# The first expert's token rows: one-hot products on TensorE instead of a gather from DRAM

## The chip, the cores and the metric

The kernel runs on one core of a Trainium2 chip. The metric is the device time of one launch in microseconds. The comparison is between the median of the runs of the kernel before and the median of the runs of the changed kernel.

## What is computed

One inference step of one decoder layer for 544 tokens: 512 of a prompt and 32 samples (8 sequences of 4). After two attention-like branches, a merge and an output projection, the layer ends in a mixture of experts, and the change lies where the one turns into the other. Cut to that part, the reference does this for every token:

```
x1 = x + merged @ w_out
h2 = rms_norm(x1, norm2)
group  = argmax of 4 group logits of h2           # w_route_group, b_route_group
e0, e1 = top 2 of the 8 experts in that group     # w_route_expert, b_route_expert
y  = x1 + sum over k of weight_k * (silu(h2 @ w_exp_gate[e_k]) * (h2 @ w_exp_up[e_k])) @ w_exp_down[e_k]
```

There are 32 experts. D is 1024 and an expert is 512 wide, so each expert has three float32 matrices of 2 MB: gate, up and down. Everything is float32.

## The kernel before, in words

The tail of the kernel is one block with two functions, `attend_and_merge` and `experts`; five engines (TensorE, VectorE, ScalarE, GpSimd, SyncE) run their own written order and wait for one another on semaphores.

**The end of `attend_and_merge`.** The 544 tokens are five tiles, taken in the order (4, 0, 1, 2, 3): tile 4 holds the 32 samples and comes first as p = 0. For each tile TensorE projects with `w_out` (`project`, L2235, and `project_samples`, L2226). VectorE adds the residual (`half`, L2557) and multiplies by the norm's gain into `h2` (L2561). ScalarE squares (L2363), takes the root (L2367) and scales `h2` by it (`scale`, L2373). SyncE stores the normalised tile to `h2_dram` (L2052); ScalarE stores the last one (L2392). Meanwhile TensorE turns the tile (`turn`, L2246) and makes the routing logits (`logits`, L2259: 8 products of 36 columns).

**Routing.** VectorE's `choose` picks two experts per token, as one-hots `oh`. TensorE's `rank` (L2264, L2266) counts how many earlier tokens went to the same expert, VectorE's `place` (L2606 to L2608) reads each token's row in its expert's list out of that, and TensorE's `table` (L2276) turns one-hots of row and expert into a table of 64 slots for each of the 32 experts. After the fifth tile VectorE turns the table into `slots` and `toks` (L2629 to L2632), which give for every slot of every expert the token that stands in it, and raises `toks_ready`. For the last tile nothing is left to project, so TensorE runs `logits(4)`, `rank(4)`, `table(4)` with pauses in which VectorE chooses and places.

**`experts`.** Three sets of weights, `first`, `big` and `second`, hold experts n, n+1 and n+2. `second[0]` is the memory of `h2`. GpSimd gathers the rows of an expert from `h2_dram` into one of three buffers in `xe` (L2762) by an indirect DMA over `toks`. TensorE transposes them (`rows_in`, L2813, 8 transposes), ScalarE copies the result to `xs` (L2884), TensorE runs gate and up (`gate_up`, L2823, 16 products of 512 columns, two at a time in the two halves of the array), ScalarE and VectorE make the hidden rows (L2888, L2926), TensorE transposes these (`hidden`, L2832, copied out by L2930) and runs `down` (L2841). GpSimd scatters the result (L2766). The order on TensorE is `gate_up(n+1)`, `hidden(n)`, `rows_in(n+2)`, `down(n)`.

**What SyncE's queue holds.** SyncE issues all weight loads of the experts, in this order:

```
big[2] of expert 1        after the last projection              (L2055)
second[1] of expert 2     after the four h2 stores have landed   (L2732)
sp.wait_ge(x_in[0], 16)                                          (L2734)
second[0], second[2] of expert 2                                 (L2735)
gate, up of expert 3      after gate_up(0): sp.wait_ge(gu_mm, 2)
down of expert 3          after down(0):    sp.wait_ge(y_mm, 2)
gate, up of expert 4      after gate_up(1)
```

and so on to expert 31 (L2739). The wait on `x_in[0]` stands for "all tokens are in `toks` and `h2` is no longer read": the first gather can only have landed when routing is over.

## Time and profile before

| | us |
|---|---|
| three runs | 1465.64, 1468.82, 1472.03 |
| their median | 1468.82 |
| the profiled execution's own time | 1464.41 |
| its span, first to last instruction | 1462.8 |
| mean granted TensorE clock | 0.918 of full |

The span is cut into stages by what the engines do. Input projections, the recurrent branch, compression and prompt attention fill the first part. The samples' attention and the merge run to about 849 us, the output projection with the routing from 849 to 933 us, and the 32 experts from 933 to 1438 us; the last 20 us add the experts' outputs. Engine rows give the time an engine was at work, and a busy TensorE is not one at its peak. The granted clock has two levels, 1.00 (2.4 GHz) and 0.50 (1.2 GHz). The DMA share says how much of the time the core's 16 DMA engines were moving packets; a share around 1 is a full set, and such rows sometimes read a little over 1.

### The profile page before, as it was taken

Reading aid. Unit: us, or ns where it says so; the run is one execution under the profiler, and the core shown is the slowest. Engines: PE = TensorE matmul, PEld = TensorE weight load, DVE = VectorE, ACT = ScalarE, POOL = GpSimd, SP = SyncE. Lnnn points to the kernel's source line nnn. Section 1 sums busy time; section 2 is a strip of 40 time slices with the busy share of each in tenths; the row PEclk is TensorE's granted clock in tenths of the full one; section 3 lists DMA queues with packets and bytes.
Section 4 is the critical chain, followed back from the end, with each engine's and each line's share of the span. In section 5 each row is a group of like instructions: output and inputs, shape, how many; then the busy total and the mean of one; then the engine's idle time right before and its main releaser. Section 6 shows DMA issues by size and latency. Waiting matters only on the chain. (4 is left out here: it accounts for less than half of the span.)

```text
span 1462.8 us, 26161 instructions
## 1 busy us (share of the span) xinstructions
PE 1224.7 (84%) x10510; PEld 751.4 (51%) x10510; DVE 507.4 (35%) x1103; ACT 270.6 (19%) x567; POOL 209.1 (14%) x239
## 2 busy tenths in 40 slices
PE   6999999798997897971588999699888888788982
PEld 5557876578996675430356855333333333233430
DVE  5232027924766566841453134212111011100113
ACT  2014013301221235640110022111011011100100
POOL 0022000200401431540201000111111111111100
PEclk9999999898999798995699999799999999989997
DMA  7242011153004762335867730699999999999995
GB/s 287 100 144 82 0 57 66 67 123 65 4 4 148 233 190 87 102 101 194 261 216 285 318 134 29 232 370 398 403 408 408 400 407 407 402 403 416 411 411 192
DMA packets 94602, 327.89 MB, mean 224 GB/s; under 512 B 25657, under 2 KB 63210, under 8 KB 80186
## 3 DMA queue, kind: packets, MB, share of 16 engines
q1 hardware_dynamic: 76170, 295.00, 53.6%
q0 software_dynamic: 10224, 22.55, 4.6%
q10 hardware_dynamic: 8096, 8.74, 1.8%
q8 instruction: 84, 1.38, 0.4%
q14 instruction: 28, 0.23, 0.0%
HBM read 309.45 MB, written 28.85 MB: 231 GB/s over the span
## 5 line engine op out<-in xcount | busy, mean ns | idle before, releaser
L2926 DVE TENSOR_TENSOR e_g<-e_g,PS 64x512 f32<-64x512 f32 x32 | 22.1, 690 | 305.4 <-ACT e_g L2888 305.4
L2823 PE MATMUL PS<-first,e_xs 128*64 128x512 f32 x352 | 88.7, 662 | 19.0 <-DMA first<-in_w_exp_up 18.3
L2823 PE MATMUL PS<-big,e_xs 128*64 128x512 f32 x352 | 84.6, 636 | 18.4 <-DMA big<-in_w_exp_up 17.6
L2823 PE MATMUL PS<-second,e_xs 128*64 128x512 f32 x320 | 78.6, 648 | 20.2 <-DMA second<-in_w_exp_up 20.2
L1032 PE MATMUL PS<-scr 128*128 128x272 f32 x352 | 84.3, 403 | 9.0 <-DMA scr<-in_w_gates 7.9
L2762 POOL DMA_INDIRECT xe<-scratch_h_dram,toks x32 | 30.4, 949 | 356.3 <-PE PS L2813 271.6
L1032 PEld LDWEIGHTS PS<-scr 128*128 128x128 f32 x352 | 68.6, 196 | 24.0 <-DMA scr<-in_w_gates 8.0
L318 PE MATMUL PS<-scr,p_w 128*128 128x272 f32 (+2 forms) x320 | 73.9, 393 | 0.0
L329 PE MATMUL PS<-p_w,scr 128*128 128x512 f32 (+1 forms) x192 | 71.0, 529 | 2.4 <-ACT p_ev L378 2.4
L2888 ACT ACTIVATE e_g<-PS 64x512 f32<-64x512 f32 x32 | 18.9, 591 | 286.9 <-PE PS L2823 286.9
L2823 PEld LDWEIGHTS PS<-first,e_xs 128*64 128x64 f32 x352 | 30.1, 152 | 76.4 <-issue 75.4
L2095 PE MATMUL PS<-big,xe 128*128 128x272 f32 x256 | 63.3, 403 | 6.2 <-DMA xe<-in_w_branch 2.9
L2823 PEld LDWEIGHTS PS<-big,e_xs 128*64 128x64 f32 x352 | 29.2, 146 | 71.8 <-issue 71.0
L318 PEld LDWEIGHTS PS<-scr,p_w 128*128 128x128 f32 (+2 forms) x320 | 58.0, 182 | 15.7 <-issue 1.0
L2934 DVE COPY e_ye<-PS 64x512 f32<-64x512 f32 x32 | 21.8, 683 | 126.3 <-PE PS L2841 126.3
L2823 PEld LDWEIGHTS PS<-second,e_xs 128*64 128x64 f32 x320 | 26.8, 149 | 70.9 <-issue 70.8
L2095 PEld LDWEIGHTS PS<-big,xe 128*128 128x128 f32 x256 | 49.2, 194 | 19.7 <-DMA xe<-in_w_branch 3.0
L1482 PE MATMUL PS<-sorted,hold 64*64 64x254 f32 x1024 | 57.8, 383 | 1.6 <-DVE sorted L1606 1.6
L2235 PE MATMUL PS<-second,big 128*128 128x512 f32 x128 | 59.1, 601 | 0.0
L2766 POOL DMA_INDIRECT scratch_y_dram<-e_ye,slots x32 | 29.9, 934 | 173.1 <-DVE e_ye L2934 165.0
L329 PEld LDWEIGHTS PS<-p_w,scr 128*128 128x128 f32 x192 | 36.2, 190 | 35.7 <-issue 30.1
L1482 PEld LDWEIGHTS PS<-sorted,hold 64*64 64x64 f32 x1024 | 39.0, 137 | 18.9 <-DVE sorted L1606 2.1
(572 smaller groups left out, 2091.9 us busy)
## 6 DMA issues: line engine op xcount, KB each, us to landing
first<-in_w_exp_gate SPq DMA_DIRECT2D x11, 2048.0 KB, 29.0
first<-in_w_exp_up SPq DMA_DIRECT2D x11, 2048.0 KB
first<-in_w_exp_down SPq DMA_DIRECT2D x11, 2048.0 KB, 24.7
big<-in_w_exp_gate SPq DMA_DIRECT2D x11, 2048.0 KB, 28.2
big<-in_w_exp_up SPq DMA_DIRECT2D x11, 2048.0 KB
big<-in_w_exp_down SPq DMA_DIRECT2D x11, 2048.0 KB, 23.9
second<-in_w_exp_up SPq DMA_DIRECT2D x10, 2048.0 KB, 33.0
second<-in_w_exp_gate SPq DMA_DIRECT2D x10, 2048.0 KB, 28.6
```

The lines of the kernel that those rows point to most:

```text
L318: last = nc.tensor.matmul(out[:, n], w[:, s % NW, c, a:a + m], src[:, c, n * TH:n * TH + TH], start=(c == 0), stop=(c == KC - 1))
L329: last = nc.tensor.matmul(out, hT[:, c, a * P:a * P + m], w[:, s % NW, c, 0:b], start=(c == 0), stop=(c == KC - 1))
L1032: last = M(gate_ps(u)[:, n], wgate[:, u % 2, c, :], hT[:, c, n * TH:n * TH + TH], start=(c == 0), stop=(c == KC - 1))
L1482: last = M(out, w1[half[g], kv, l, :], rhs, start=(l == 0), stop=(l == 31))
L2095: last = M(product_ps(u)[:, k], wb[:, v % NWB, k, c, :], oT[:, k, c, ns], start=(c == 0), stop=(c == 3))
L2235: last = M(PS[0:rows[i], 512 * (n % 2):512 * (n % 2) + 512], mT[:, c, i * P:i * P + rows[i]], wo[hf][:, c, :], start=(c == 0), stop=(c == ...
L2762: pool.indirect_dma_start(xe[:, b, :], None, io["h2_dram"], bass.IndirectOffsetOnAxis(ap=rows, axis=0), bounds_check=T - 1, oob_is_err=Fal ...
L2766: pool.indirect_dma_start(io["y2_dram"], bass.IndirectOffsetOnAxis(ap=rows, axis=0), ye[:, b, :], None, bounds_check=2 * T - 1, oob_is_err ...
L2823: last = M(ps, xs[:, b, c, :], w[s][m][:, c * DE:c * DE + DE], start=(c == 0), stop=(c == KC - 1))
L2888: A(g[:, b, :], psG, ACT.Silu).then_inc(silu_out, 1)
L2926: V.tensor_tensor(g[:, b, :], g[:, b, :], psU, ALU.mult).then_inc(h_out, 1)
L2934: V.tensor_copy(ye[:, b, 0:DE], psY[0]).then_inc(y_out, 1)
```

## The change

The first expert's rows are no longer gathered. While they are still on the chip, each tile of normalised rows is the stationary operand of 8 products whose moving operand is a one-hot matrix `hot0` (tokens of the tile by 64 slots of expert 0). Their sum over the five tiles is the transposed rows of expert 0, in the bank of PSUM where `rows_in(0)` left them before.

- VectorE gets three short instructions per tile (`first_rows`): the token's slot if it chose expert 0, compared with 0..63 for both choices, and the two added. For tiles 0 to 3 of the order they stand behind the signal `hot_ready`; for the last tile they stand ahead of `is_row` and of that signal.
- TensorE gets `first_rows(p)`. All five stand behind `logits(4)`: 0 and 1 ahead of `rank(4)`, 2 ahead of `table(4)`, 3 and 4 behind it. A product of the identity with zeroed memory opens the accumulation.
- The samples' normalised rows move from `h2[:, 0]` to `xe[0:32, 0:1024]`, so that tile p = 4 doesn't overwrite them; VectorE's wait for their store goes, a wait for the zeroing of `xe` comes.
- GpSimd starts with the gather of expert 1. SyncE's wait on `x_in[0]` becomes a wait on `x_mm`, the last of the added products. The counts of arrivals for the buffers are adapted.

```diff
+        hot0, slot0 = t("m_hot0", [P, 5, CAP]), t("m_slot0", [P, 2])
+        pair0 = t("m_pair0", [P, 2, CAP])
+        h2_samples = xe[0:TSM, 0:D]
+        def normed(p):
+            return h2_samples if p == 0 else h2[:, p % 4]
...
+            def first_rows(p):
+                i = order[p]
+                pe.wait_ge(h2_ready, p + 1)
+                pe.wait_ge(hot0_ready, p + 1)
+                if p == 0:
+                    pe.wait_ge(xe_zeroed, 1)
+                    M(PS[:, 0:KC * CAP], cst["ident"][0:TSM, :], xe[0:TSM, D:D + KC * CAP], start=True, stop=False)
+                for c in range(KC):
+                    last = M(PS[:, c * CAP:c * CAP + CAP], normed(p)[0:rows[i], c:D:KC], hot0[0:rows[i], i, :],
+                             start=False, stop=(p == 4 and c == KC - 1))
+                if p == 4:
+                    last.then_inc(routed["x_mm"], 1)
...
             turn(4, 1)
             logits(4)
+            first_rows(0)
+            first_rows(1)
             rank(4)
+            first_rows(2)
             table(4)
+            first_rows(3)
+            first_rows(4)
...
-                V.tensor_tensor(h2[0:TSM, 0], x1[0:TSM, 4, :], n2[0:TSM, :], ALU.mult).then_inc(xn_ready, 2)
+                dve.wait_ge(xe_zeroed, 1)
+                V.tensor_tensor(h2_samples, x1[0:TSM, 4, :], n2[0:TSM, :], ALU.mult).then_inc(xn_ready, 2)
...
-                if p == 4:
-                    dve.wait_ge(first_stored, 16)
...
+            def first_rows(p):
+                i = order[p]
+                link(V.scalar_tensor_tensor(out=slot0[:], in0=ef[:, i], scalar=float(4 * T), in1=rr[:, i], op0=ALU.mult, op1=ALU.add))
+                link(V.tensor_tensor(pair0[:], cst["iota_c"][:, 0:CAP].unsqueeze(1).to_broadcast([P, 2, CAP]),
+                                     slot0[:].unsqueeze(2).to_broadcast([P, 2, CAP]), ALU.is_equal))
+                link(V.tensor_tensor(hot0[:, i], pair0[:, 0], pair0[:, 1], ALU.add))
+                dve.sem_inc(hot0_ready, 1)
...
                 link(V.reduce_sum(rr[:, i], t2[:], AX_X))
+                if p == 4:
+                    first_rows(p)
                 link(V.tensor_tensor(is_row[:], cst["iota_c"].unsqueeze(1).to_broadcast([P, 2, 2 * CAP]),
                                      rr[:, i].unsqueeze(2).to_broadcast([P, 2, 2 * CAP]), ALU.is_equal))
                 dve.sem_inc(hot_ready, 1)
+                if p < 4:
+                    first_rows(p)
...
-            sp.wait_ge(x_in[0], 16)
+            sp.wait_ge(x_mm, 1)
...
-            for n in range(NX):
+            for n in range(1, NX):
                 gather(n, toks[:, n:n + 1])
...
-            rows_in(0, 0, 16)
             gate_up(0, 0, 0, 16)
```

TensorE at the end of routing, before. `second1` and `second2` are the two halves of `w_out`, `m_ohs` and `m_cum` the operands of `rank`, `m_is_row` that of `table`; x8 counts products, each of which the profile shows as two instructions.

```order
L2259 MATMUL PS<-m_wr,cst 128x36 x8
L2264 MATMUL PS<-m_ohs,cst 128x32
L2266 MATMUL PS<-m_cum,cst 128x32
L2276 MATMUL PS<-m_hot,m_is_row 64x16 x4
L2804 UNCONDITIONAL_BRANCH
L2813 MATMUL PS<-cst,xe 128x64 x8
L2823 MATMUL PS<-first,e_xs 64x512 x16
```

The same place in the changed kernel; `m_hot0` is the new one-hot, `xe` and `second0` hold the normalised rows.

```order
L2268 MATMUL PS<-m_wr,cst 128x36 x8
L2295 MATMUL PS<-xe,cst 128x512
L2297 MATMUL PS<-m_hot0,xe 128x64 x8
L2297 MATMUL PS<-m_hot0,second0 128x64 x8
L2273 MATMUL PS<-m_ohs,cst 128x32
L2275 MATMUL PS<-m_cum,cst 128x32
L2297 MATMUL PS<-m_hot0,second0 128x64 x8
L2285 MATMUL PS<-m_hot0,m_is_row 64x16 x4
L2297 MATMUL PS<-m_hot0,second0 128x64 x16
L2846 UNCONDITIONAL_BRANCH
L2865 MATMUL PS<-first,e_xs 64x512 x16
```

The 8 transposes of `rows_in(0)` are gone from between routing and the first gate and up; 41 products came in three places ahead of it.

VectorE for the last tile, before, from the read of the rank to the table of tokens:

```order
L2606 TENSOR_TENSOR m_t2<-m_oh,PS 128x64
L2607 TENSOR_REDUCE cst<-m_t2 128x2
L2608 TENSOR_TENSOR m_is_row<-cst 128x256
L2627 COPY cst<-m_cum 128x32
L2629 TENSOR_SCALAR m_empty<-PS 64x32
```

and in the changed kernel:

```order
L2640 TENSOR_TENSOR m_t2<-m_oh,PS 128x64
L2641 TENSOR_REDUCE cst<-m_t2 128x2
L2631 SCALAR_TENSOR_TENSOR m_slot0<-cst 128x2
L2632 TENSOR_TENSOR m_pair0<-cst,m_slot0 128x128
L2634 TENSOR_TENSOR m_hot0<-m_pair0 128x64
L2644 TENSOR_TENSOR m_is_row<-cst 128x256
L2665 COPY cst<-m_cum 128x32
L2667 TENSOR_SCALAR m_empty<-PS 64x32
```

Three instructions came between the token's row and `is_row`, on which `table(4)` waits.

## Rows read from the trace of the kernel before

**Rows 1.** Table by stretch: from:to and length, busy of five engines, clock, DMA share, GB/s.

```profile
941.00:952.00 11.00, 10.31 (x41) 3.43 (x39) 0.00 (x0) 1.88 (x2) 0.94 (x1) 0.71 0.96 349
952.00:965.00 13.00, 11.93 (x64) 5.42 (x66) 1.80 (x3) 2.38 (x4) 1.87 (x2) 1.00 0.98 379
965.00:967.00 2.00, 2.00 (x12) 0.60 (x10) 0.59 (x1) 0.59 (x1) 0.00 (x0) 1.00 0.15 49
980.00:1300.00 320.00, 266.94 (x1236) 107.24 (x1234) 44.83 (x94) 35.65 (x60) 38.73 (x41) 0.93 1.01 404
```

**Rows 2.** Waits of SyncE's queue: who, for whom, us in total, times, longest.

```profile
SPq L2735 <- DMA xe<-scratch_h_dram,toks: 8.9, 1, 8.9
```

**Rows 3.** Timeline of SyncE's queue: start us, length us, line, transfer.

```profile
931.36 0.33 SPq L2732 DMA_DIRECT2D second<-in_w_exp_up  x1
940.56 0.33 SPq L2735 DMA_DIRECT2D second<-in_w_exp_gate  x1
...
966.40 0.33 SPq L2739 DMA_DIRECT2D first<-in_w_exp_down  x1
```

**Rows 4.** Timeline of all engines, routing's end to the first down; brackets: idle before.

```profile
923.28 1.93 PE L2259 MATMUL PS<-m_wr,cst 128*128 128x36 f32 x16
...
928.78 0.63 PE L2264 MATMUL PS<-m_ohs,cst 128*128 128x32 f32 x2 [3.57 <-DVEq L2596]
...
929.23 0.61 PE L2266 MATMUL PS<-m_cum,cst 128*128 128x32 f32 x2
...
929.96 0.22 DVE L2606 TENSOR_TENSOR m_t<-m_oh,PS 128x64 f32<-128x64 f32 x1 [0.29 <-PE PS L2266]
...
930.47 0.42 DVE L2608 TENSOR_TENSOR m_is_row<-cst 128x256 f32<-128x256 f32 x1
931.00 1.03 PE L2276 MATMUL PS<-m_hot,m_is_row 128*64 128x16 f32 x8 [1.16 <-DVEq L2610]
...
932.59 0.17 DVE L2632 TENSOR_SCALAR toks<-slots 64x32 int32<-64x32 int32 x1
...
933.79 1.02 POOL L2762 DMA_INDIRECT xe<-scratch_h_dram,toks  x1 [83.78 <-DVEq L2633]
...
940.68 1.12 PE L2813 MATMUL PS<-cst,xe 64*128 64x64 f32 x8 [8.65 <-DMA xe<-scratch_h_dram,toks]
...
942.49 9.50 PE L2823 MATMUL PS<-first,e_xs 128*64 128x512 f32 x32 [0.69 <-ACT e_xs L2884]
...
951.92 1.09 PE L2813 MATMUL PS<-cst,xe 64*128 64x64 f32 x8
...
953.70 7.09 PE L2823 MATMUL PS<-big,e_xs 128*64 128x512 f32 x32 [0.69 <-ACT e_xs L2884]
...
962.68 3.65 PE L2841 MATMUL PS<-first,big 128*64 128x512 f32 x16 [0.39 <-DVE big L2930]
```

**Rows 5.** Timeline of TensorE while it projects: a projection, and one tile's logits.

```profile
857.08 3.70 PE L2235 MATMUL PS<-second,big 128*128 128x512 f32 x8
...
908.87 1.87 PE L2259 MATMUL PS<-m_wr,cst 128*128 128x36 f32 x16
910.58 4.97 PE L2235 MATMUL PS<-second,big 128*128 128x512 f32 x11
```

**Rows 6.** The gathers' line, all 32: time from issue to landing, us.

```profile
DMA to landing us min/median/max: 3.4/8.8/10.6
```

**Rows 7.** Table by stretch, as in rows 1, for the granted clock.

```profile
343.00:469.00 126.00, 120.53 (x3768) 116.48 (x3766) 85.61 (x214) 30.67 (x85) 27.05 (x20) 1.00 0.14 38
323.00:327.50 4.50, 4.50 (x142) 4.50 (x139) 4.06 (x7) 0.00 (x0) 0.00 (x0) 0.85 1.39 155
927.00:931.00 4.00, 1.06 (x4) 0.93 (x5) 3.07 (x15) 1.28 (x1) 0.00 (x0) 0.50 0.73 305
```

**Rows 8.** Groups by form, TensorE, 343 to 469 us: busy us, mean ns; idle before.

```profile
L1145 PE MATMUL PS<-z,r_sp 64*64 64x32 f32 x416 | 23.7, 219 | 0.0
```

**Rows 9.** Timeline of TensorE from 318 to 334 us: start us, length us.

```profile
323.16 4.45 PE L1100 MATMUL PS<-r_AR,r_E 64*64 64x8 f32 x128
```

More of the change, by code:

```diff
@@ L2051, in _ @@
                 sp.wait_ge(h2_ready, p + 1)
[L2052 removed]
+                sp.dma_start(io["h2_dram"][i * P:i * P + rows[i], :], normed(p)[0:rows[i]]
                              ).then_inc(h2_stored if p else first_stored, 16)
@@ L2372, in scale @@
                 act.wait_ge(xn_ready, 2 * p + 2)
-                A(h2[0:r, p % 4], h2[0:r, p % 4], ACT.Copy, scale=ss[0:r, p:p + 1]).then_inc(h2_ready, 1)
+                A(normed(p)[0:r], normed(p)[0:r], ACT.Copy, scale=ss[0:r, p:p + 1]).then_inc(h2_ready, 1)
             square(0, 0)
@@ L2854, in _ @@
                 if n + 2 < NE:
-                    rows_in(n + 2, (n + 2) % NX, 16 * ((n + 2) // NX + 1))
+                    rows_in(n + 2, (n + 2) % NX, arrivals_of(n + 2))
                 if n >= LAST:
@@ L2870, in overflow @@
                 n = j + NE
-                rows_in(n, 0, 16 * j + (16 * ((NE - 1) // NX + 1) + 16))
+                rows_in(n, 0, 16 * j + (16 * ((NE - 1) // NX) + 16))
                 gate_up(n, 0, 0, 16 * j + (last0 + 16))
@@ L3031, in tail @@
     w_in = [[sem(f"w_in{s}_{m}") for m in range(3)] for s in range(3)]
-    routed = {k: sem("t_" + k) for k in ("toks_ready", "h2_stored", "first_stored")}
+    routed = {k: sem("t_" + k) for k in ("toks_ready", "h2_stored", "first_stored", "x_mm")}
     with nc.Block() as block:
```

6 lines of the change are left out of this document (4 added, 2 removed).

## Prediction

> **What bounds the kernel now.** I read the trace from the last long stage backwards. The table by stretch comes first: through the experts the DMA engines are full (980 to 1300 us: share 1.01, 404 GB/s [rows 1]), while TensorE is busy 267 of 320 us. So from about 967 us on the time is bytes of weights divided by bandwidth, and a change at the head of the experts can shorten the run only by making that full stretch begin, or be fed, earlier. The question is where the DMA engines stood still before it.
>
> Second, the issues and waits of SyncE's queue. The load of expert 2's up matrix goes out at 931.36 us; then SyncE waits 8.9 us for the first gather and issues the other two at 940.56 [rows 2, 3]. After that it waits for `gate_up(0)` and at last, until 966.40 [rows 3], for `down(0)`. The share is 0.96 and 0.98 from 941 to 965 us, but 0.15 from 965 to 967 [rows 1]: the queue had run dry before `down(0)` released the next loads. From then on it is full.
>
> Third, the timeline of all engines from routing's end to `down(0)`, the chain that set 966.40 [rows 4]. The last logits start at 923.28; TensorE idles 3.57 us until `rank(4)` at 928.78; `table(4)` runs at 931.00; `toks` is ready at 932.76; the gather is issued at 933.79 and its rows are used at 940.68, after 8.65 us of idle TensorE; gate and up begin at 942.49, take 9.43 us instead of the next expert's 7.1, and `down(0)` runs from 962.68 to 966.33. The granted clock explains the 9.43: it is 0.50 from 927 us [rows 7] and for the first half of that stretch (0.71 as the mean of 941 to 952 [rows 1]).
>
> **The change part by part.**
>
> *Pace of the added products.* An added product has a stationary operand of 128 columns and 64 moving ones. The nearest row is the logits: eight products, sixteen instructions, stationary 128x128, 36 moving columns; they start at 908.87 and the next work starts at 910.58 [rows 5], so 0.107 us an instruction and 1.71 us for eight products. 64 columns are still fewer than what fills that time: 512 moving columns take 3.70 / 8 = 0.46 us [rows 5], so 64 take an eighth, 0.06. I take 1.71 us per tile at full clock. At the low level the nearest rows are `rank(4)`: its second product starts 0.45 us after its first [rows 4], 0.22 us an instruction, 3.6 us for eight products.
>
> The samples' tile has 32 rows. Nothing in the rows shows a stationary operand of 32 rows and 128 columns; the lower end is a quarter of the above, 0.43 us, the upper end the same 1.71. I take 1.71, since the transposes of `rows_in`, with 64 rows and 128 columns, need 1.12 / 8 = 0.14 us each [rows 4], no less than the 128-row ones. In the Trainium skill, "TensorE: Matmul & The Clock Gate", section "LDWEIGHTS (loading the stationary operand)", a weight load goes by its columns and not by its rows; by that page 1.71 stands, and by the share of rows `x_mm` would come 1.3 us earlier.
>
> *The chain at full clock.* The logits issue until 923.28 + 1.71 = 925.0. The opening product (512 columns, two instructions) takes 0.9, to 925.9. Tiles 0 and 1 take 3.4, to 929.3. `rank(4)` could start at 928.78, so it comes 0.5 later, but at full clock its 1.06 us (928.78 to 929.84) shrink to about 0.5: VectorE reads the rank at about 929.9, as before. VectorE then has three more instructions before `is_row`; the one of 128x64 elements took 0.22 and the one of 128x256 0.42 [rows 4], so about 0.22 + 0.30 + 0.22 plus starts, 0.8 us. `hot0` of the last tile is ready at 931.2, `is_row` at 931.7. Tile 2 runs from 929.8 to 931.5, `table(4)` to 932.4 (0.6 at full clock against 1.03), tiles 3 and 4 take 3.4 more: `x_mm` at 935.9. The copy by ScalarE stays (0.69 between transposes and gate [rows 4]), so gate and up start at 936.6 instead of 942.49: **5.9 us earlier**. `toks` comes 0.3 us later, at 933.1, since the 0.8 us on VectorE are half paid back by the faster table.
>
> *The clock.* If TensorE no longer pauses, the 9.43 us become 7.1: `gate_up(0)` ends at 943.7 instead of 951.92. That is 8.2 us earlier, and the chain behind it (951.92 to 966.33, 14.4 us) gives `down(0)` at 958.1.
>
> *What DVE's other insertions and the moved samples cost.* For tiles 0 to 3 the 0.8 us stand behind `hot_ready` and ahead of a `half` or `stats` that waits for TensorE or ScalarE; TensorE's order before `logits(4)` is unchanged, and it never waits there for VectorE's `place` except through `table`, which has its signal already. Nothing. If that cover were gone, four times 0.8 us. The wait on `xe_zeroed` is for GpSimd's memset, which starts when the merge ends, ahead of the samples' projection: nothing. ScalarE's `scale` and both h2 stores keep their places: nothing.
>
> *The gather of expert 1.* It becomes the first one, issued about 934.2 us and needed when `gate_up(0)` ends at 943.7. Gathers landed 3.4 to 10.6 us after issue, median 8.8 [rows 6]: 937.6 to 944.8. At worst 1.1 us late; I take nothing. The Trainium skill, "DMA: Bandwidth & Descriptors", section "Anatomy of one DMA", puts a gpsimd-path DMA at 2.0 us and its bytes at 436 GB/s. By that page the removed gather was worth under 3 us; the trace shows 933.79 to 940.68, so the row decides, and the page would change only the wait for this second gather, to none.
>
> *Where the sum is capped.* TensorE's chain would give 8.2 us, but the DMA engines must still carry the same weights. From about 932 us the loads ahead of `down(0)`'s are five matrices of 2 MB, 10.5 MB, and about 0.7 MB of gathers. In the changed kernel they never lack an issue: up at 931.36, gate and down of expert 2 at 936 (up still running), gate and up of expert 3 at 943.8, down of expert 3 at 958.4. So 11.1 MB at the rate of a busy stretch: 379 GB/s (952 to 965 [rows 1]) gives 29.3 us, end at 961.3; 404 GB/s gives 27.5 and 959.5; 349 (941 to 952) gives 31.8 and 963.8. Before, the same point was reached at 967.0 (issue 966.40 and the start of its packets). The gain is 967.0 minus these: 5.7, 7.5 and 3.2 us. I take the row nearest in kind and place, 379, and round to **5.5 us**, less than TensorE's 8.2, which is therefore not fully used.
>
> *Sum.* 1464.4 (the profiled execution's own time) minus 5.5 is 1458.9. The median of the runs shown is 4.4 above that execution, so for a median of runs: 1468.8 - 5.5 = **1463.3 us**, 0.4% less.
>
> **The rivals.**
>
> *The clock falls under the added stream (slower).* The added products move 64 columns in the time that 256 would take at full pace. Against a fall: from 343 to 469 us TensorE worked through 3768 narrow products, with 32 columns the commonest form, at clock 1.00 throughout [rows 7, 8]. For it: 128 back-to-back products of 8 columns from 323.16 on, with no pause, lost the clock before 327.5 (mean 0.85) [rows 7, 9], and the change puts 16-column products and the 36-column logits into the same stretch. If the level drops where it did before, at 927, the rest of tile 0 and tile 1 end near 931.9, the rank is read at 933.0, `table(4)` stands behind a slow tile 2 and starts at 936.4, tiles 3 and 4 end at 944.7 and gate starts 3 us later than before, still slow. `toks` is 5 us late as well. The full DMA stretch begins 3 us later: 1467.4 for the execution, **1471.8** for the median. It decides at 0.18 us an instruction: above it the 80 instructions reach past 942.49. To be slower by over 0.5% it would need 4.3 us more, 0.05 us more on each of the 80.
>
> *The clock falls late, or gather 1 is late.* A drop after `rank(4)` costs tiles 3 and 4 some 2 us and leaves gate and up at 9.4: `down(0)` near 962.8, gain 3 us: **1465.8**.
>
> *The cap is higher than I say.* If the loads run at 404 GB/s from the start, TensorE's chain and the DMA engines meet at 959 to 959.5 and the gain is 7.5 us or a little more: **1461.3**.
>
> *The change does nothing.* The wait on the first gather goes and SyncE waits as long on `x_mm`: that needs `x_mm` at 940.5, a mixture of the two clock cases; 1468.8. The next row of the timeline that would then be late is `x_mm` itself.
>
> **How the numbers follow.** Forecast, capped by the DMA engines: 0.56. Cap higher: 0.16. Clock or gather late: 0.12. Nothing: 0.05. Clock falls early: 0.11. The runs before spread by 3 us either side of their median, so each case is blurred by some 2 us. The range reaches from the upper cap less that blur, 1458.5, to the slow-clock case with part of it, 1470.5. About 0.5%, 7.3 us, is what a measurement of this kernel can tell from no change; the line is at 1461.5. The high cap crosses it in half its cases and more, the forecast in one of four: faster 0.27. The slow-clock case crosses 1476.2 only with its extra price: slower 0.04. The rest, 0.69, lies within.
>
> **What would show it.** Right: granted clock 1.00 from 923 to 937 us; added products at 0.107 us an instruction; SyncE's gate of expert 2 near 936 instead of 940.56; gate and up in 7.1 us; DMA share near 1 through 958 to 967, with no row like the 0.15. Wrong: clock 0.50 before `table(4)`; a share well below 1 between the second up load and gate; TensorE waiting on gather 1; or a gain above 8 us, which would mean that the full stretch isn't bound by bytes.

## The result, and the profile after

| | us |
|---|---|
| forecast, and its range | 1463.3, 1458.5 to 1470.5 |
| changed kernel, median of 15 runs | 1473.74 (1470.76 to 1478.36) |
| kernel before, median of 15 runs beside them | 1468.82 (1464.61 to 1472.37) |
| ratio, 95% interval | 1.0033, 1.0019 to 1.0047 |
| profiled execution after, and its span | 1474.34, 1472.7 |

The change made the kernel 0.3% slower where 0.4% faster was forecast, and the time lies above the range.

The trace of the changed kernel answers [rows 1] with this table by stretch (length, busy time and instructions of five engines, granted clock, DMA share, GB/s):

```profile
925.90:929.30 3.40, 3.40 (x24) 2.99 (x23) 1.42 (x9) 2.36 (x5) 0.00 (x0) 1.00 0.89 323
929.40:949.80 20.40, 20.40 (x90) 20.13 (x89) 4.68 (x24) 1.70 (x4) 1.99 (x2) 0.50 0.49 184
...
990.00:1300.00 310.00, 258.45 (x1195) 105.00 (x1191) 43.49 (x92) 34.43 (x58) 35.83 (x38) 0.92 1.01 405
```

The experts' full stretch reads as before: 1.01 and 405 GB/s against 404. The second row is the news. For 20.4 us TensorE never pauses and has 0.50 of its clock, while the DMA engines are half idle (0.49): they wait for SyncE, and SyncE waits for the added products. Its row answers to [rows 2]: 15.0 us instead of 8.9.

```profile
SPq L2777 <- PE PS L2297: 15.0, 1, 15.0
```

The timeline of the changed kernel, all engines, answers to [rows 4]; line 2297 is the added product:

```profile
925.99 1.93 PE L2268 MATMUL PS<-m_wr,cst 128*128 128x36 f32 x16
...
927.85 1.12 PE L2295 MATMUL PS<-xe,cst 32*128 32x512 f32 x2
...
928.81 3.83 PE L2297 MATMUL PS<-m_hot,xe 32*128 32x64 f32 x16
...
932.57 4.07 PE L2297 MATMUL PS<-m_hot,second 128*128 128x64 f32 x16
...
936.43 0.58 PE L2273 MATMUL PS<-m_ohs,cst 128*128 128x32 f32 x2
...
937.25 4.03 PE L2297 MATMUL PS<-m_hot,second 128*128 128x64 f32 x16
937.55 0.22 DVE L2640 TENSOR_TENSOR m_t<-m_oh,PS 128x64 f32<-128x64 f32 x1 [5.21 <-PE PS L2275]
...
941.21 1.04 PE L2285 MATMUL PS<-m_hot,m_is_row 128*64 128x16 f32 x8
942.17 7.88 PE L2297 MATMUL PS<-m_hot,second 128*128 128x64 f32 x32
...
942.80 0.17 DVE L2670 TENSOR_SCALAR toks<-slots 64x32 int32<-64x32 int32 x1
...
950.08 0.33 SPq L2777 DMA_DIRECT2D second<-in_w_exp_gate  x1
...
950.74 10.00 PE L2865 MATMUL PS<-first,e_xs 128*64 128x512 f32 x32 [0.69 <-ACT e_xs L2925]
```

Its weight loads as groups (PEld; busy us, mean ns of one), 925 to 951 us:

```profile
L2297 PEld LDWEIGHTS PS<-m_hot,second 128*128 128x128 f32 x64 | 15.5, 335 | 0.2
L2297 PEld LDWEIGHTS PS<-m_hot,xe 32*128 32x128 f32 x16 | 4.0, 328 | 0.4 <-issue 0.2
L2268 PEld LDWEIGHTS PS<-m_wr,cst 128*128 128x128 f32 x16 | 1.9, 191 | 0.0
```

A tile's 16 instructions take 3.8 to 4.0 us, not 1.71. Two tiles therefore outlast the pause of 3.57 us, the rank product starts 10.4 us behind the logits' start instead of 5.5, and VectorE stands idle 5.21 us for it. TensorE does not pause between the logits and the last added product, so all five tiles lie on its way to the first gate and up.

The stages before the projections vary by a few microseconds between executions (the last logits start at 923.28 before, 925.99 after); from the first projection to the last logits' start both traces take 74.0 us. So from here on I count from that start. "Rank read" is VectorE's first read of the last rank, "toks" the end of the instruction that writes `toks`, "gate starts" and "it takes" are the first expert's gate and up on TensorE. "Rest" is from the end of `down(0)` to the end of the trace:

| us behind the last logits' start | rank read | toks | gate starts | it takes | `down(0)` ends | rest |
|---|---|---|---|---|---|---|
| before | 6.7 | 9.5 | 19.2 | 9.50 | 43.1 | 496.5 |
| after | 11.6 | 17.0 | 24.8 | 10.00 | 49.1 | 497.6 |

The head became 6.0 us longer and the rest 1.1. These two traces differ by 7.2 us, the medians by 4.9: the profiled execution of the kernel before lies 4.4 us below its median, so a trace says where the time went, and the medians how much.

### The profile page after: what moved, and what is told of

The parts are those of the page before. It is cut to its first block and busy times, and to the rows that moved or that the text cites. A ratio compares the mean times of both kernels' runs of the same rounds, so it can differ in the third digit from the quotient of the medians.

```text
span 1472.7 us, 26329 instructions
## 1 busy us (share of the span) xinstructions
PE 1248.1 (85%) x10584; PEld 771.5 (52%) x10584; DVE 510.4 (35%) x1118; ACT 270.5 (18%) x567; POOL 206.8 (14%) x238
## 3 DMA queue, kind: packets, MB, share of 16 engines
q1 hardware_dynamic: 76170, 295.00, 53.1%
## 5 line engine op out<-in xcount | busy, mean ns | idle before, releaser
L2929 ACT ACTIVATE e_g<-PS 64x512 f32<-64x512 f32 x32 | 18.9, 591 | 286.8 <-PE PS L2865 286.8
L2104 PEld LDWEIGHTS PS<-big,xe 128*128 128x128 f32 x256 | 49.1, 194 | 20.0 <-DMA xe<-in_w_branch 3.0
L2808 POOL DMA_INDIRECT scratch_y_dram<-e_ye,slots x32 | 29.8, 931 | 177.1 <-DVE e_ye L2975 169.1
```

What stands on the lines that cost most here:

```text
L2104: last = M(product_ps(u)[:, k], wb[:, v % NWB, k, c, :], oT[:, k, c, ns], start=(c == 0), stop=(c == 3))
L2808: pool.indirect_dma_start(io["y2_dram"], bass.IndirectOffsetOnAxis(ap=rows, axis=0), ye[:, b, :], None, bounds_check=2 * T - 1, oob_is_err ...
L2929: A(g[:, b, :], psG, ACT.Silu).then_inc(silu_out, 1)
```

## The experiments

My first theory was the clock: it fell under the narrow stream of the added products and made them slow, and with the clock held the change would give what I forecast. The rival was that these products are slow at any clock. Twelve kernels followed (the letters in the quoted expectations are each run's own). Lines shown with a start time are of a run's timeline of TensorE, lines with from:to of its table by stretch, unless another view is named. In the unit of the table above, with the time of each beside the kernel before on the same chip:

| | rank read | toks | gate starts | takes | `down(0)` ends | rest | median, ratio (95%) |
|---|---|---|---|---|---|---|---|
| e1_fill | 9.4 | 13.2 | 29.8 | 7.09 | 51.3 | 495.3 | 1477.71, 1.0065 (1.0040 to 1.0091) |
| e2_wide | 18.8 | 27.7 | 40.4 | 8.86 | 63.6 | 496.3 | 1488.92, 1.0136 (1.0110 to 1.0161) |
| e3_late | 6.7 | 10.4 | 29.8 | 8.97 | 53.1 | 495.4 | 1478.85, 1.0072 (1.0048 to 1.0097) |
| e4_swap | 11.5 | 16.9 | 18.3 | 10.04 | 42.7 | 497.2 | 1467.63, 0.9994 (0.9976 to 1.0012) |
| e5_fit | 6.4 | 8.8 | 20.0 | 9.23 | 43.6 | 495.7 | 1466.09, 1.0001 (0.9980 to 1.0021) |
| e6_pair | 6.4 | 10.4 | 11.8 | 9.97 | 36.1 | 499.3 | 1461.23, 0.9965 (0.9947 to 0.9983) |
| e7_loads | 6.4 | 11.3 | 12.7 | 9.71 | 42.1 | 495.1 | 1465.76, 0.9993 (0.9975 to 1.0011) |
| e8_early | 6.7 | 10.4 | 14.4 | 9.43 | 38.2 | 496.6 | 1479.15, 1.0087 (1.0057 to 1.0116) |
| e9_strides | 6.7 | 10.4 | 14.4 | 9.68 | 38.4 | 496.5 | 1479.24, one run |
| e10_contiguous | 9.9 | 15.0 | 21.9 | 9.94 | 46.2 | 497.3 | 1471.79, 1.0027 (1.0007 to 1.0048) |
| e11_clock_alone | 6.4 | 8.8 | 19.4 | 7.09 | 40.9 | 496.3 | 1464.53, 0.9986 (0.9969 to 1.0003) |
| e12_pair_held | 6.4 | 10.4 | 11.8 | 7.09 | 37.8 | 496.2 | 1462.82, 0.9970 (0.9956 to 0.9984) |

The kernels before beside them had medians of 1468.64 (e1 to e4), 1466.55 (e5 to e8) and 1468.83 (e9 to e12).

### The kernel before, with its pauses filled (e1_fill)

```diff
+            def fill(n):
+                for _ in range(n):
+                    M(PS[:, 2048:2560], cst["ident"], x1[:, 0, 0:512], start=True, stop=True)
...
             logits(4)
+            fill(8)
             rank(4)
+            fill(3)
             table(4)
+            fill(18)
```

> The kernel before, with nothing changed but 29 products of 512 columns whose result nobody reads, put into TensorE's pauses at the end of routing: 8 behind logits(4), 3 behind rank(4), 18 behind table(4). Theory A (the granted clock is what the head of the experts pays for): the clock stays at 1.00 from the logits to the first gate and up, which then take 7.1 us instead of 9.4, and table(4) 0.6 instead of 1.0; the first down ends 2.5 to 3 us sooner and the run is about 2.7 us shorter. Rival B (the clock does not matter there, since transfers bound the head): gate and up get shorter but the first expert loads and the end of the run stay where they were, 0 +/- 1 us.

The clock stayed at 1.00 and gate and up took 7.09 us. But the run was 0.65% slower, by my own slip: a product is two instructions of 0.44 us, so 0.89 and not 0.44, and 18 of them reached far past the gather.

```profile
939.69 15.72 PE L2308 MATMUL PS<-x,cst 128*128 128x512 f32 x36
...
957.12 7.09 PE L2831 MATMUL PS<-first,e_xs 128*64 128x512 f32 x32 [0.69 <-ACT e_xs L2892]
```

What follows: products of 512 columns in the pauses keep the clock at this place. What that is worth stayed open until e11_clock_alone.

### The changed kernel with wide products among the narrow (e2_wide)

```diff
+                    if c % 4 == 3 and not (p == 4 and c == KC - 1):
+                        M(PS[:, 2048:2560], cst["ident"], x1[:, 0, 0:512], start=True, stop=True)
```

> The changed kernel with nine more products of 512 columns whose result nobody reads, two in the eight products of each tile (one in the last). Theory A (the added products are slow because TensorE's clock fell under a stream of 64-column products): the clock holds 1.00, an added product's instruction takes 0.107 us instead of 0.245, the gate of expert 0 begins 17 to 18 us after the last logits begin (24.8 in the changed kernel, 19.2 before) and takes 7.1 us; the run is 8 us shorter than the changed kernel although it does more work, some 3 us shorter than before. Rival C (the stationary operand, read with a stride of 8 elements, loads slowly by itself): the clock is 1.00, the instructions stay near 0.24, the gate begins 28 us after the logits and the run is 1 to 3 us longer than the changed kernel.

The clock fell all the same, 3.1 us behind the logits' start (929.57). By then none of the wide ones had run:

```profile
931.17 2.07 PE L2300 MATMUL PS<-x,cst 128*128 128x512 f32 x2
```

So the run does not show whether they could have kept the clock. What it shows is that a wide product after every fourth narrow one did not bring it back: it stayed at 0.50 until 970.5, 3.6 us into gate and up, and a wide product took 1.8 to 2.0 us. This kernel never reached the state that it was made for, and says nothing on which theory holds.

### All forty products behind the table (e3_late)

```diff
             logits(4)
-            first_rows(0)
-            first_rows(1)
             rank(4)
-            first_rows(2)
             table(4)
-            first_rows(3)
-            first_rows(4)
+            for p in range(5):
+                first_rows(p)
```

> The changed kernel with all 40 products of the first expert's rows behind table(4); only the opening product stays ahead of rank(4). Theory A: the clock falls all the same, so the products take 19.6 us and start 9 us after the last logits begin; toks is ready as early as in the kernel before (9.5 us after the logits instead of 17.0), the gate begins about 29 us after them (24.8 in the changed kernel) and the run is some 4 us longer than the changed kernel. Rival D (what costs is that rank(4) and table(4) stand behind slow products): with routing undisturbed the gate begins no later than in the kernel before, 19 us, and the run is no longer than before.

The rank was read and `toks` was ready 6.7 and 10.4 us behind the logits' start, near the 6.7 and 9.5 of before, so the place of the products sets these two. But the gate came at 29.8, 5 us later than in the changed kernel, since no product stood in a pause any more. Having rank and `toks` on time gave nothing back; the time that TensorE needs for the products is what counts:

```profile
934.70 4.07 PE L2294 MATMUL PS<-m_hot,xe 32*128 32x64 f32 x16
938.70 15.49 PE L2294 MATMUL PS<-m_hot,second 128*128 128x64 f32 x64
```

### Operands exchanged (e4_swap), and in two halves of the array (e6_pair)

Here the one-hot is the stationary operand, 64 columns of it, and the rows stream in their natural order; ScalarE and VectorE copy the sum to `xe` and `rows_in(0)` transposes it. Tiles 0 to 3 stand behind the logits, tile 4 behind `rank(4)`.

```diff
-                for c in range(KC):
-                    last = M(PS[:, c * CAP:c * CAP + CAP], normed(p)[0:rows[i], c:D:KC], hot0[0:rows[i], i, :],
-                             start=False, stop=(p == 4 and c == KC - 1))
+                for hf in range(2):
+                    last = M(PS[0:CAP, 512 * hf:512 * hf + 512], hot0[0:rows[i], i, :],
+                             normed(p)[0:rows[i], 512 * hf:512 * hf + 512], start=(p == 0), stop=(p == 4))
```

> The first expert's rows by the same one-hot products with the operands exchanged: hot0 (64 columns) is stationary, the normalised rows move, two products of 512 columns a tile. The sum is the 64 rows themselves, copied to xe by ScalarE and VectorE in halves and then transposed by rows_in(0) as a gathered expert. Tiles 0 to 3 of the order stand ahead of rank(4), the last ahead of table(4). Theory A: wide products keep the clock at 1.00; a tile takes 0.9 us; the gate begins 11 to 12 us after the last logits (19.2 before) and takes 7.1 us, TensorE's chain reaches the first down 9 to 10 us sooner, and the run is 5 to 6 us shorter than before, since the loads then bound the head. If the loads do not bound it (rival E), it is 9 us shorter. If the removed gather was worth nothing because SyncE's loads come no earlier (rival B), 0 to 1 us.

The same slip as in e1_fill: a tile is 1.9 us and not 0.9. Four of them took 8.9 us (928.50 to 937.35), with the clock at 0.50 from 930.4 to 933.9, and delayed the rank as much as in the changed kernel (11.5). The gate still came 0.9 us earlier than before, and the time was that of before. The next kernel differs in where the second half's sum lies, partitions 64 to 127, and in the copy that reads it there; so the two products of a tile use different columns of the array.

```diff
-                    last = M(PS[0:CAP, 512 * hf:512 * hf + 512], hot0[0:rows[i], i, :],
+                    last = M(PS[CAP * hf:CAP * hf + CAP, 512 * hf:512 * hf + 512], hot0[0:rows[i], i, :],
...
-            V.tensor_copy(xe[0:CAP, 512:D], PS[0:CAP, 512:D]).then_inc(routed["x_rows"], 1)
+            V.tensor_copy(xe[0:CAP, 512:D], PS[CAP:2 * CAP, 512:D]).then_inc(routed["x_rows"], 1)
```

> The exchanged operands again, but the two products of a tile go to the two column halves of the array, as gate and up do: PSUM rows 0 to 63 for the left half of the row, 64 to 127 for the right half. A tile should take 0.9 us instead of 1.8, so that four tiles fit the 3.6 us pause ahead of rank(4). Theory A: the rank is read at 6.7 us after the logits' start again (11.45 in the run with exchanged operands), the gate starts at 11.5 to 12 and takes 7.1 (clock held) to 10 (fallen), the first down ends at 33.5 to 36.5. Rival E (what follows the first down costs a constant 495.3 to 497.6 us, as in the six traces so far): the run is 7 to 9 us shorter than before. Rival F (the loads bound the head from there on, as the prediction had it): it is 5.5 us shorter at most and the stretch behind the first down grows by 2 to 4 us.

```profile
925.61 1.07 PE L2294 MATMUL PS<-xe,m_hot 32*64 32x512 f32 x4
926.62 2.79 PE L2294 MATMUL PS<-second,m_hot 128*64 128x512 f32 x12
929.34 0.41 PE L2273 MATMUL PS<-m_ohs,cst 128*128 128x32 f32 x2
...
935.56 9.97 PE L2869 MATMUL PS<-first,e_xs 128*64 128x512 f32 x32 [0.80 <-ACT e_xs L2930]
```

Now a tile takes 0.93 us, four of them fit the pause, and the gate starts 7.4 us earlier than before. Ratio 0.9965 (0.9947 to 0.9983): the change's idea works, with another product. Two things were left. Gate and up ran at half clock (9.97), and of the 6.9 us by which `down(0)` ended earlier, 2.8 came back as a longer rest (499.3), as the expectation's rival F had it. By stretch, around the end of `down(0)` at 959.88 us:

```profile
958.00:962.00 4.00, 4.00 (x22) 1.43 (x20) 0.68 (x1) 0.59 (x1) 0.54 (x1) 1.00 1.04 429
```

The hole of [rows 1], 0.15 at 965 to 967, is gone: at the same place in the chain the DMA engines never run dry. An earlier TensorE has less and less to give there.

### Fills of the right length (e5_fit)

As e1_fill with 4, 1 and 8 products.

> The kernel before with the pauses filled as in the run with 29 products, but sized by what a product of 512 columns took there (0.89 us, two instructions of 0.44): 4 behind logits(4), 1 behind rank(4), 8 behind table(4). Counted from the start of the last logits, in the kernel before the rank is read at 6.7 us, the gate of expert 0 starts at 19.2 and takes 9.5, the first down ends at 43.0. Theory A (clock): same starts, the gate takes 7.1, the first down ends at 40.4 and the run is 2.6 us shorter, 0.2%. Rival B (transfers bound the head): no change at the end of the run.

The gather landed 0.8 us later in this execution, the fill ran out at 941.8, TensorE idled 3.04 us, and the clock fell at 944.16, ahead of gate and up (9.23 us). Inconclusive; 3 products were missing.

### e6_pair with loads issued earlier (e7_loads)

```diff
             sp.dma_start(X[2], expert_matrix(io, 2, 1)).then_inc(w_in[1][2], 16)
+            for m in (1, 2):
+                sp.dma_start(second[m][:], expert_matrix(io, m, 2)).then_inc(w_in[2][m], 16)
...
-            sp.dma_start(w[2][1], expert_matrix(io, 1, 2)).then_inc(w_in[2][1], 16)
...
-            for m in (0, 2):
-                sp.dma_start(w[2][m], expert_matrix(io, m, 2)).then_inc(w_in[2][m], 16)
+            sp.dma_start(w[2][0], expert_matrix(io, 0, 2)).then_inc(w_in[2][0], 16)
```

> The same, with expert 2's up and down loads issued right behind the last projection (their memory held w_out), 9 and 14 us earlier; only its gate load waits for the last added product. If bytes bound the head (rival F) this gains 2 to 4 us over the run with column halves; if the first down binds (rival E) it gains nothing, 0 +/- 1 us, and may lose 1 us where the h2 stores and the gathers of experts 1 and 2 share the engines with these loads.

A new wait took the gain. The two loads now went out ahead of the last store of normalised rows; GpSimd waited for such a store (that the loads delayed it is inferred, from their place alone), and expert 1's gather was late in turn. The timelines of GpSimd and TensorE:

```profile
936.23 1.03 POOL L2808 DMA_INDIRECT xe<-scratch_h_dram,toks  x1 [88.29 <-DMA scratch_h_dram<-second]
```
```profile
946.61 1.11 PE L2859 MATMUL PS<-cst,xe 64*128 64x64 f32 x8 [2.98 <-DMA xe<-scratch_h_dram,toks]
948.41 9.29 PE L2869 MATMUL PS<-big,e_xs 128*64 128x512 f32 x32 [0.69 <-ACT e_xs L2930]
```

In the pause of 2.98 us the clock fell once more (946.07), and the second gate and up took 9.29 us instead of 7.09. The profiled execution, 1460.02, is 5.7 us below this kernel's median; from the logits' start to the end it is 1.7 us longer than e6_pair's, where the medians differ by 4.5. So the trace shows a loss, and not all of it.

### The products where the clock is full (e8_early)

Tiles 0, 1 and 2 stand among the projections, 3 and 4 behind the logits and the table.

```diff
                 project(i, 0, range(4, 8))
+                first_rows(q - 2)
...
             logits(4)
-            first_rows(0)
-            first_rows(1)
+            first_rows(3)
             rank(4)
-            first_rows(2)
             table(4)
-            first_rows(3)
             first_rows(4)
```

> The changed kernel with the added products of tiles 0, 1 and 2 of the order among the projections, tile 3 behind logits(4) and only the last tile behind table(4); the sum stands in another PSUM bank. Theory A: among the projections the clock is 1.00 and an added instruction takes 0.107 us (0.245 in the changed kernel): three tiles and the opening product cost 6 us ahead of the last logits; behind them the gate starts at 13 to 15 us and the first down ends at 37 to 39, so the run is within 2 us of the kernel before. Rival C (strided loads of the stationary operand are slow at any clock): 0.2 us an instruction among the projections, 11 us ahead of the logits, the run 5 us longer than before.

This decided against the clock as the cause of the slow products (rival C of the expectation). From 911.30 to 915.00 the granted clock was 1.00, and a tile took 3.6 us there:

```profile
911.37 3.79 PE L2297 MATMUL PS<-m_hot,second 128*128 128x64 f32 x16
```

The groups of weight loads (PEld) of this kernel, 905 to 945 us, busy us and mean ns of one:

```profile
L2244 PEld LDWEIGHTS PS<-second,big 128*128 128x128 f32 x58 | 10.3, 191 | 9.1 <-issue 9.1
L2297 PEld LDWEIGHTS PS<-m_hot,second 128*128 128x128 f32 x32 | 7.9, 333 | 0.7 <-issue 0.5
L2268 PEld LDWEIGHTS PS<-m_wr,cst 128*128 128x128 f32 x32 | 3.9, 192 | 1.0 <-issue 1.0
```

Three loads of one shape and one type, and only that of the added products takes 333 ns. What sets it apart in the code is `c:D:KC`: its columns are every 8th element. The gate came 14.4 us behind the logits, but the run was 12.6 us longer than before (1.0087), where rival C had said 5. The last logits start 90.7 us behind the first projection instead of 74.0, 16.7 us later. The three tiles and the opening product are 12.0 of these; another 1.7 are the samples' projection, which ran partly at the low level (0.68 from 854.8 to 860.1) as it did in e1_fill, e2_wide and e3_late. And tile 0 lost the clock among the projections: it fell at 889.6 and came back at 896.4, and the projections behind the tile took 6.39 us instead of 3.65.

```profile
887.19 3.83 PE L2297 MATMUL PS<-m_hot,xe 32*128 32x64 f32 x16
890.96 6.39 PE L2244 MATMUL PS<-second,big 128*128 128x512 f32 x8
```
```profile
890.00:896.00 6.00, 6.00 (x11) 3.03 (x11) 0.00 (x0) 0.00 (x0) 0.00 (x0) 0.50 0.00 0
```

Tiles 1 and 2, of 128 rows, stood between projections in the same way and kept 1.00; tile 0 has 32 rows. The same came in e9_strides (0.50 from 890.6 to 897.4). Why the clock fell there and not in the other two stays open.

### The spacing of the stationary operand (e9_strides)

In e8_early, tile by tile another spacing: every 4th element for tile 0, neighbours for 1, every 2nd for 2, every 8th for 3 and 4.

```diff
+                st = (4, 1, 2, 8, 8)[p]
                 for c in range(KC):
+                    at = c // st * st * P + c % st
-                    last = M(PS[:, 3072 + c * CAP:3072 + c * CAP + CAP], normed(p)[0:rows[i], c:D:KC], hot0[0:rows[i], i, :],
+                    last = M(PS[:, 3072 + c * CAP:3072 + c * CAP + CAP], normed(p)[0:rows[i], at:at // (st * P) * st * P + st * P:st], hot0[0:rows[i], i, :],
```

> The kernel that puts tiles 0, 1 and 2 among the projections, where the clock stays at 1.00, with the columns of each product's stationary operand taken at another spacing: every 4th for the tile of 32 rows (0), neighbouring ones for tile 1, every 2nd for tile 2, every 8th as before for tiles 3 and 4. So the first expert gets its rows with features in another order, and the output is another one; the number, shape and place of the products stay. Theory A (the spacing in memory of the stationary operand sets the pace): 16 instructions of tile 1 take 1.7 to 1.9 us with weight loads of 190 ns, as the logits' do, tile 3's 3.6 with loads of 333 ns; tiles 0 and 2 lie between, by how far apart the elements may be. Theory B (the form of the product does it, 128 loaded columns against 64 streamed ones, or the small operand): all tiles take 3.6 us and 333 ns a load whatever the spacing. The time itself says nothing here; only the rows by tile do.

```profile
887.84 3.76 PE L2299 MATMUL PS<-m_hot,xe 32*128 32x64 f32 x16
...
912.15 1.89 PE L2299 MATMUL PS<-m_hot,second 128*128 128x64 f32 x16
...
931.55 1.99 PE L2299 MATMUL PS<-m_hot,second 128*128 128x64 f32 x16
...
944.38 4.05 PE L2299 MATMUL PS<-m_hot,second 128*128 128x64 f32 x16
```

| spacing, floats | tile, us | mean of a load, ns |
|---|---|---|
| 1 | 1.89 | 192 |
| 2 | 1.99 | 196 |
| 4 (32 rows) | 3.76, the last 1.0 at 0.50 | 322 (323 for the 12 loads at 1.00) |
| 8 | 4.05, partly at 0.50 (3.79 at 1.00 in e8_early) | 334 |

The spacing in memory, theory A of this run, is shown: same products, same shape, same place, 1.9 us with neighbours. The step lies between every 2nd and every 4th float. The spacing of 4 was tried on the tile of 32 rows alone; at a spacing of 8 the rows made no difference (328 ns for 32, 335 for 128 in the changed kernel).

The Trainium skill, "SBUF — State Buffer", section "Specifications (TRN2)", says that the memory is read in lines of 16 bytes and that full bandwidth needs at least two hits in each line. Four floats fill such a line, so a spacing of 2 gives two hits and one of 4 a single one. The trace agrees, with 196 against 322 ns.

### Neighbouring features in the changed kernel (e10_contiguous)

```diff
-                    last = M(PS[:, c * CAP:c * CAP + CAP], normed(p)[0:rows[i], c:D:KC], hot0[0:rows[i], i, :],
+                    last = M(PS[:, c * CAP:c * CAP + CAP], normed(p)[0:rows[i], c * P:c * P + P], hot0[0:rows[i], i, :],
```

> The changed kernel with one edit: each of the 40 products loads 128 neighbouring features instead of every 8th (the features reach the first expert in another order, so its output is another one; everything else stays). This gives the products the price that the prediction gave them. Theory A (spacing): a tile takes 1.8 us at full clock and 3.4 to 3.6 at half; the rank product is back at 6.4 to 6.9 us behind the logits' start (11.57 in the changed kernel), the table product and the words by about 10 to 12 (16.98), the first gate_up starts at 13.3 where the clock holds and at 18 to 19 where it falls from 3.4 us on as before (24.75), so the time is 1463 to 1469 against 1469 of before. Theory B (form): as the changed kernel, 24.7 us and 1474. Were the clock the cause of the slow products and not the spacing, this run would be the changed kernel's too.

```profile
928.79 2.58 PE L2297 MATMUL PS<-m_hot,xe 32*128 32x64 f32 x16
931.30 3.67 PE L2297 MATMUL PS<-m_hot,second 128*128 128x64 f32 x16
...
940.14 7.09 PE L2297 MATMUL PS<-m_hot,second 128*128 128x64 f32 x32
```
```profile
930.00:947.00 17.00, 17.00 (x83) 16.73 (x82) 4.17 (x21) 1.49 (x3) 1.98 (x2) 0.50 0.54 203
```

With the price that I had given the products, the kernel still lost: the clock fell at 929.80, in tile 0, though TensorE did not pause once, and from there a tile took 3.6 us. The gate started 2.7 us later than before. That is my rival "the clock falls under the added stream", 3 us and 1471.8. The run gave 1471.79, with the interval of its ratio 1 to 7 us above the kernel before, so that the times agree to a tenth is luck. The spacing adds what is between this kernel and the changed one: in the traces 2.8 us at the gate and 2.9 at the end of `down(0)`. The ratios, 1.0027 and 1.0033, do not tell the two kernels apart.

### The clock by itself (e11_clock_alone)

The kernel before with fills of 4, 1 and 11.

> The kernel before with unread products of 512 columns in the pauses: 4 behind the last logits, 1 behind the last rank product, 11 behind the last table product, at 0.89 us each, so that they end about when the first gather lands (17.9 us behind the logits' start) and none delays rank, table or gate. It prices the clock by itself: nothing else changes. Theory A (a busy TensorE keeps the clock, and what it gives back is the cold first gate_up, 9.50 against 7.09, less what the loads take back): clock 1.00 through the stretch, gate_up 7.1, the end of down(0) at 40.6 instead of 43.05, ratio 0.998 to 0.999. Rival (the loads' landing sets the pace of the first experts, so that a warm gate_up gains nothing): down(0) ends 2.4 us earlier but the stretch behind it is 2.4 us longer, ratio 1.000.

```profile
933.03 9.71 PE L2308 MATMUL PS<-x,cst 128*128 128x512 f32 x22
944.45 7.09 PE L2831 MATMUL PS<-first,e_xs 128*64 128x512 f32 x32 [0.69 <-ACT e_xs L2892]
```
```profile
926.00:943.00 17.00, 16.57 (x55) 7.91 (x56) 5.27 (x28) 3.38 (x7) 2.92 (x3) 1.00 0.76 280
```

Rank, `toks` and gate stand within 0.7 us of where they stood, gate and up take 7.09, `down(0)` ends 2.2 us earlier and the rest is as long as before (496.3). The time, 0.9986 (0.9969 to 1.0003), agrees with the expected 0.998 to 0.999 but isn't told apart from 1.000 by its interval; the trace is the firmer witness. Beside e10_contiguous this is the pair to remember: 17.00 of 17 us busy, nearly all with narrow products, at 0.50, and 16.57 of 17 busy, mostly with products of 512 columns, at 1.00.

### e6_pair with the clock held (e12_pair_held)

```diff
             rank(4)
+            fill(512)
             first_rows(4)
             table(4)
+            fill(256)
...
             rows_in(0, 0, None)
+            M(PS[:, 2048:2304], cst["ident"], x1[:, 0, 0:256], start=True, stop=True)
```

> The version with the one-hot as stationary operand, the rows streamed and the two halves in the two column halves of the array (ratio 0.9965 so far), with unread products of 512 columns behind the last rank product and of 256 columns behind the last table product and behind the first expert's transposes, where TensorE waited 1.64, 0.59 and 0.80 us. Its first gate_up ran at half clock from 934.59 and took 9.97 us. Theory A (the clock can be held and its price is on the path): gate_up takes 7.1 us, down(0) ends 2.5 us earlier, about 33.6 us behind the logits' start instead of 36.13; ratio about 0.995. Rival (from here on the loads' bytes set the pace): down(0) ends earlier by less, or as much with the stretch from there to the end longer by it than 499.3 us; ratio 0.9965 as it was.

```profile
938.12 7.09 PE L2875 MATMUL PS<-first,e_xs 128*64 128x512 f32 x32 [0.20 <-ACT e_xs L2937]
946.80 1.12 PE L2865 MATMUL PS<-cst,xe 64*128 64x64 f32 x8 [1.58 <-DMA xe<-scratch_h_dram,toks]
948.60 9.98 PE L2875 MATMUL PS<-big,e_xs 128*64 128x512 f32 x32 [0.69 <-ACT e_xs L2937]
```

Gate and up took 7.09 us, but TensorE now reached expert 1's rows before their gather had landed, waited 1.58 us, and the clock fell there (947.64): the second gate and up took 9.98. So 2.9 us of clock were saved once and paid once, and `down(0)` ended at 37.8 instead of 36.1. The ratio, 0.9970 (0.9956 to 0.9984), is e6_pair's within the interval. Both beat the kernel before and the changed one; e6_pair is the simpler.

## Why the prediction was wrong

**Two steps failed**, and either was enough. The first is *Pace of the added products*. I took the logits' row [rows 5], 0.107 us an instruction and 1.71 us a tile, as nearest because it has the same shape. It measured 0.24 us in the changed kernel and 0.23 at full clock in e8_early, since its stationary operand is read at every 8th float and the logits' is not. I even bounded the number of rows of the operand, which changes nothing (328 ns for 32 rows, 335 for 128 in the changed kernel), and never its spacing, though `c:D:KC` stood in the diff. The sum used the price for all five tiles.

A hint was in the trace of the kernel before. Its transposes of gathered rows read every 8th element too, those of the hidden rows every 4th (L2832); those of the routing read neighbours (L2246). Groups of weight loads, 900 to 1100 us:

```profile
L2813 PEld LDWEIGHTS PS<-cst,xe 64*128 64x128 f32 x96 | 11.7, 204 | 9.5 <-issue 9.5
...
L2832 PEld LDWEIGHTS PS<-cst,e_g 64*128 64x128 f32 x40 | 5.5, 210 | 8.1 <-issue 8.1
...
L2246 PEld LDWEIGHTS PS<-cst,x 128*128 128x128 f32 x16 | 1.9, 141 | 1.9 <-issue 1.6 <-DVE x L2557 0.3
```

I had used line 2813 for its pace per instruction [rows 4] and did not look at its loads. In the Trainium skill, "TensorE: Matmul & The Clock Gate", section "LDWEIGHTS (loading the stationary operand)", the time of a load goes by its columns alone. On rows the traces agree; on spacing they do not, 192 against 333 ns for the same 128 columns, and the measurement decides.

The second is *The clock*: "If TensorE no longer pauses, the 9.43 us become 7.1". TensorE did not pause, the clock fell at 929.34, ahead of `table(4)` as my sign of being wrong had it, and gate and up took 10.00. I had weighed this rival at 0.11 and argued against it with 126 us of narrow products at 1.00 [rows 7, 8]. The row that was right was the other one, the products of 8 columns that lost the clock [rows 7, 9]. Both counts there are of instructions, not of products: the 128 are 64 products. Why the long narrow stretch kept the clock, no run here shows, and what made it fall in tile 0 is not shown either, only that it did.

**The two together** are the error, and they overlap. e10_contiguous has the price of the spacing removed and gives what the clock alone does to the change: 1471.79, 8.5 above the forecast. The spacing alone has no run. An estimate for it with the clock held takes e8_early's 3.6 us a tile at 1.00, 1.9 us for the logits, 1.0 for the opening product, 0.5 for the rank's two products, 0.6 for the table, 0.7 for the copy and 7.1 for gate and up: these end some 30 us behind the logits' start, 1 us later than before, so about 1470, 6 to 7 above the forecast. The changed kernel has both and is 10.4 above it. The rival had its size right for the price that it assumed, gate 3 us later against e10_contiguous's 2.7; in the changed kernel it was 5.5. Its point of decision held too: 0.18 us an instruction, against a measured 0.24.

**DVE's insertions** were right: the three instructions took 0.16, 0.29 and 0.23 us in the trace after, and those of tiles 0 to 3 cost nothing: 74.0 us from the first projection to the last logits in both traces.

**The gather of expert 1** was nothing in the changed kernel, since gate and up came so late. No run contradicts "at worst 1.1 us" for the head that I had forecast: e12_pair_held waited 1.6 us for it, but it wanted the rows 18.9 us behind the logits' start where the forecast had 20.4, and they had landed at 20.5; in e7_loads, 3.0 us, the gather itself was issued 3.6 us later than in e6_pair. What I had not priced is what such a wait brings with it: the clock fell in both, which cost another 2.2 to 2.9.

**The cap** by bytes, 5.5 us, could not show in the changed kernel. From the logits' start to the end the trace of before has 539.5 us, e6_pair 535.5, e8_early 534.8, e9_strides 534.9 and e12_pair_held 534.0, gains of 4.1 to 5.5 us. No kernel gained more than the cap, but in three of them `down(0)` ended only 4.6 to 5.2 us earlier, so they never asked for more. Only e6_pair did, with 6.9, and gave 2.8 back. Its trace shows where: it kept the 6.9 us through the next three downs, and then TensorE waited for an up matrix, 75.6 us behind the logits' start; the trace of before has its first such wait behind the head at 95.3.

```profile
999.39 8.78 PE L2869 MATMUL PS<-second,e_xs 128*64 128x512 f32 x32 [1.92 <-DMA second<-in_w_exp_up]
```
```profile
1018.58 8.78 PE L2823 MATMUL PS<-first,e_xs 128*64 128x512 f32 x32 [2.02 <-DMA first<-in_w_exp_up]
```

The first is e6_pair's, the second of before. This fits the cap, in one trace; that it has just the size of 5.5 is not shown.

**The end of the range**, 1470.5, cut this rival in half. It should have reached it: the one term with no row of its own in the trace was the stream of the new products, and both things that went wrong were in it.

## What to carry to other kernels

Two operands of one shape are not one price: look at the step in the last axis of the stationary operand before you take a row as nearest, and prefer a form in which it is not read so (here: one-hot stationary, rows streamed in their natural order, halves in the two column halves of the array, ratio 0.9965). Work put into a pause must be shorter than the pause at the slow clock, since narrow products did not hold it here, even without a gap. When a head gets shorter, the next wait ends it: here a gather issued on the same old signal, and with its pause the clock.

## What was not expected of the hardware

- Reading 128 stationary fp32 columns took 192 ns for neighbours, 196 at every 2nd, 322 at every 4th and 333 at every 8th, at full clock (of the loads at every 4th a quarter came after the clock had fallen, 323 for the others); at half clock it was 332 for neighbours in e10_contiguous and 335 at every 8th in the changed kernel. So the gaps and the clock do not multiply.
- TensorE busy without a gap for 17 us at a granted clock of 0.50 (e10_contiguous), and a tile of 32 rows between full-clock projections that lost the clock for 6.8 us where two of 128 rows kept it (e8_early).
- A single pause of 1.58 us behind a full-clock gate and up, and the next 7.1 us of work became 9.98 (e12_pair_held). Filling the earlier pauses had moved the fall of the clock there from the first gate and up to the second.
- Two products of 64 stationary columns in different column halves of the array took 0.93 us a pair where one after the other they took 1.9.
